# Prompt attention for pairs of heads on halves of the TensorE array, with a feature-major result kept on chip

**Profiler page.** One profiled execution on the slowest core, in us unless ns is written; L12 is line 12 of the kernel. 1 busy time (PEld: TensorE's weight loads), 2 busy tenths in 40 slices (PEclk: granted clock), 3 DMA queues, 4 the chain that ended last, 5 costly groups with the idle time before them and its releaser, 6 DMA issues. The chain is left out here.

```text
span 2535.2 us, 32455 instructions
## 1 busy us (share of the span) xinstructions
PE 2072.4 (82%) x9999; PEld 1344.6 (53%) x10000; DVE 976.3 (39%) x2516; ACT 566.6 (22%) x1292; POOL 118.7 (5%) x174
## 2 busy tenths in 40 slices
PE   7899999688566762999977999999499739999991
PEld 4454555355354552878866777877445314444440
DVE  1221222122188884044434555555233413333334
ACT  1111111211122220022214565555211101111110
POOL 0000000000000001000000000000000030000004
PEclk9999999899766655699997799999799869999996
DMA  7111111444300003322315433322333516775226
GB/s 258 50 45 39 43 50 45 150 141 160 126 11 21 21 22 51 101 67 88 88 49 168 162 113 107 103 99 91 115 101 101 190 34 232 280 260 197 89 83 228
DMA packets 180897, 277.29 MB, mean 109 GB/s; under 512 B 42284, under 2 KB 147532, under 8 KB 180284
## 3 DMA queue, kind: packets, MB, share of 16 engines
q1 hardware_dynamic: 167500, 203.59, 25.3%
q0 software_dynamic: 8704, 55.85, 6.1%
q10 hardware_dynamic: 4608, 16.78, 1.6%
HBM read 226.59 MB, written 78.95 MB: 121 GB/s over the span
## 5 line engine op out<-in xcount | busy, mean ns | idle before, releaser
L218 PE MATMUL p_acc<-p_w,p_hT 128*128 128x384 f32 (+2 forms) x1152 | 419.9, 527 | 27.2 <-DVE p_hT L276 27.2
L218 PEld LDWEIGHTS p_acc<-p_w,p_hT 128*128 128x128 f32 x1152 | 223.1, 194 | 222.5 <-issue 146.0
L2226 PE MATMUL m_hid<-m_w,m_xT 128*128 x512 | 237.0, 617 | 13.2 <-DMA m_w<-in_moe_w 10.4
L1023 PE MATMUL pa_sc<-pa_kT,pa_qT 128*128 128x512 f32 (+4 forms) x528 | 197.4, 480 | 1.1 <-ACT pa_qT L1078 1.1
L1048 PE MATMUL pa_op<-pa_v,pa_pT 128*128 128x64 f32 (+1 forms) x1452 | 196.2, 278 | 0.0
L1162 DVE CUSTOM_DVE_ANT_0 pa_p<-pa_sc,pa_mask 128x256 f32<-128x256 f32 (+7 forms) x192 | 117.3, 611 | 195.4 <-PE pa_sc L1023 116.9
L1048 PEld LDWEIGHTS pa_op<-pa_v,pa_pT 128*128 128x128 f32 (+1 forms) x1452 | 184.4, 198 | 11.2 <-issue 10.0
L2226 PEld LDWEIGHTS m_hid<-m_w,m_xT 128*128 128x128 f32 x512 | 97.8, 196 | 133.7 <-issue 133.7
L2170 PE MATMUL m_acc<-m_wo,m_catT 128*128 128x512 f32 (+1 forms) x288 | 134.8, 624 | 9.6 <-DVE m_st L2462 5.8
L1105 ACT ACTIVATE pa_p<-pa_p,pa_nb 128x256 f32<-128x256 f32 (+7 forms) x192 | 126.2, 657 | 73.1 <-DVE pa_nb L1165 72.6
L2607 DVE COPY m_xT<-m_tp 128x512 f32<-128x512 f32 x32 | 22.1, 692 | 297.3 <-PE m_tp L2218 297.3
(11 more groups left out here) (353 smaller groups left out, 2505.4 us busy)
## 6 DMA issues: line engine op xcount, KB each, us to landing
m_w<-in_moe_w SPq DMA_DIRECT2D x48, 1024.0 KB, 9.8
sa_kv<-in_cache_a SPq DMA_DIRECT2D x20, 1536.0 KB
out_a_s<-in_cache_a POOLq DMA_DIRECT2D x8, 3048.0 KB
sc_x<-in_cache_c SPq DMA_DIRECT2D x136, 128.0 KB
tmp_ys<-m_cat ACTq DMA_DIRECT2D x16, 512.0 KB, 2.9
tmp_ys<-m_x ACTq DMA_DIRECT2D x16, 512.0 KB, 3.2
p_w<-in_w_in SPq DMA_DIRECT2D x4, 1536.0 KB, 11.3
p_w<-in_w_in SPq DMA_DIRECT2D x3, 2048.0 KB, 17.1
```

Of the source, the lines that this page charges most:

```text
L218: last = pe.matmul(acc[c % 4][:, 0:cw], hT[:, k, :], w[:, k, c0:c0 + cw], start=k == 0, stop=k == KD - 1)
L1023: last = pe.matmul(sc[u % 2][:, lo:hi], qT[s][:, j, pr, :], kT[x][:, kp, k0 * C + lo:k0 * C + hi], start=True, stop=True)
L2226: last = pe.matmul(hid[s][:, :], xT[:, k, :], w13[:, bass.ds(e % WB * KD + k, 1), :].rearrange("p o n -> p (o n)"), start=k == 0, stop=k = ...
```

**Timings so far.**

| | us |
|---|---|
| median of 3 runs | 2545.53 (2540.66 to 2553.93) |
| span of the profiled execution | 2535.2 |
| own time of the profiled execution | not given apart from its span |
| TensorE busy | 2072.4 (82%) |
| VectorE busy | 976.3 (39%) |
| ScalarE busy | 566.6 (22%) |
| mean granted TensorE clock | 0.878 of full |

**Reference program.**

```python
s = jnp.einsum('bnqgrd,bnkgd->bngrqk', qb, keys) * SCALE
p, lse = masked_softmax(s, mask[None, :, None, None])
o = jnp.einsum('bngrqk,bnkgd->bnqgrd', p.astype(vals.dtype), vals)
```

**Modification.** Two parts. In `prompt_attention` a unit is a pair of heads. For scores the two heads lie on rows 0-63 and 64-127 of the array and write to two banks of `sc`; zeroed halves of `qT` are gone. For values the roles are swapped: v (64 columns) is stationary and the transposed probabilities move, so the result comes out with features on partitions, one head on 0-63 and one on 64-127 of `op`. Chunks beyond the diagonal tile are no longer taken, and the compressed job has one chunk of 64. Scores go in blocks of 512 and are masked block by block and head by head; the fills hold up to four transposes each, across both heads, and go to ScalarE and VectorE in turn, starting with ScalarE in every unit. Since a query is now a column, its factor (1 / sum, times the sigmoid gate in group C) is written 64 wide, transposed by TensorE (`shares`), copied by ScalarE and multiplied in by VectorE (`out`), which adds the three branches into a `catT` kept on chip. Masks are loaded once, and queries once for A and once for C in each tile; the loops of the mix's tiles are written out.

In `mix_and_experts` the prompt tiles of w_o read that `catT`; only the 256 columns of group B are loaded and transposed (two instead of eight transposes). The gates remain for the sample tile. To make room, `wo` lies in the buffers of the experts' weights (`big`), so that only expert 0 is loaded before the last w_o matmul and experts 1 and 2 after it; several smaller buffers are shared. Rows of w_o for group C are loaded in the order of the pairs, in two transfers.

```diff
+    LAG, PAIRS, NT = 2, 3, PT
+    UA, UJ = len(jobs) * PAIRS, len(jobs)
+    sizes = [P, HD, P, P]
+    units = []
+    for n in range(NT):
+        for ji, job in enumerate(jobs):
+            first, number = job[5][n]
+            if ji == 1:
+                first, number = 0, 1
+            elif number > n + 1 - first:
+                number = n + 1 - first
+            for pr in range(PAIRS):
+                units.append((n, ji, pr, first, number))
...
+            total = 2 * units[u][4]
+            for lo in range(0, total, 4):
+                of_unit[u].append((len(fills), lo, min(lo + 4, total)))
+                fills.append("dve" if lo % 8 else "act")
...
+        catT = t["catT"] = keep.enter_context(nc.sbuf_tensor("catT", [P, KD, SEQ], F32))
...
+        mask = [sb(f"mask{ji}", [P, w]) for ji, w in enumerate((SEQ, 120, SEQ, CWIN + P))]
...
+        p = [[sb(f"p{s}{j}", [P, SEQ]) for j in range(2)] for s in range(3)]
+        pT = [sb(f"pT{s}", [P, 2 * NT, P]) for s in range(2)]
...
+        sc = [[ps(f"sc{s}{j}", [P, 512]) for j in range(2)] for s in range(2)]
...
+                    if x == 0:
+                        sp.dma_start(mask[0][:, :], jobs[0][2](NT - 1, 0, NT)).then_inc(const_in, 16)
+                        sp.dma_start(zg[:, :, :], t["zr"][0:SEQ, Z_G:Z_W].rearrange("(n p) c -> p n c", p=P)
+                                     ).then_inc(const_in, 16)
+                        sp.dma_start(mask[1][:, :], t["mask_cmp"][:, 16:136]).then_inc(const_in, 16)
+                        sp.dma_start(mask[2][:, :], jobs[2][2](NT - 1, 0, NT)).then_inc(const_in, 16)
+                        sp.dma_start(mask[3][:, :], jobs[3][2](NT - 1, NT - 1 - CWIN // P, CWIN // P + 1)
+                                     ).then_inc(const_in, 16)
...
+                    for b, (lo, hi) in enumerate(blocks[u]):
+                        B = block0[u] + b
+                        after(pe, masked, 2 * (B - 1))
+                        for j in range(2):
+                            r = slice(HD * j, HD * j + HD)
+                            last = pe.matmul(sc[B % 2][j][:, 0:hi - lo], qT[y][n % 2][r, pr, :],
+                                             kT[ji][r, two[j][2], first * C + lo:first * C + hi], start=True, stop=True)
+                        last.then_inc(scored, 1)
...
+                def transposes(u):
+                    n, ji, pr, first, number = units[u]
+                    C = sizes[ji]
+                    for f, lo, hi in of_unit[u]:
+                        taken(pe, f - 2)
+                        after(pe, exped, 2 * u + 1 + (hi > number))
+                        for i in range(lo, hi):
+                            j, c = divmod(i, number)
+                            last = pe.transpose(tp[f % 2][0:C, i - lo, :], p[u % 3][j][:, c * C:(c + 1) * C], ident[:, :])
+                        last.then_inc(filled, 1)
...
+                    for c in range(number):
+                        for j in range(2):
+                            vc = two[j][3]
+                            last = pe.matmul(op[J % 2][HD * j:HD * j + HD, pr * P:(pr + 1) * P],
+                                             v[ji][0:C, first + c, vc * HD:vc * HD + HD],
+                                             pT[u % 2][0:C, j * number + c, :], start=c == 0, stop=c == number - 1)
...
+                def shares(u):
+                    J = job_of(u)
+                    f = of_job[J]
+                    taken(pe, f - 2)
+                    pe.wait_ge(rec, REC * (J + 1))
+                    for pr in range(PAIRS):
+                        last = pe.transpose(tp[f % 2][:, pr, :], rw[J % 2][:, 2 * pr:2 * pr + 2, :].rearrange(
+                            "p j d -> p (j d)"), ident[:, :])
+                    last.then_inc(filled, 1)
...
+                for s in range(STEPS):
+                    if s < NU:
+                        scores(s)
+                    if s in queries_at:
+                        queries(*queries_at[s])
+                    if 0 <= s - LAG < NU:
+                        transposes(s - LAG)
+                    if 0 <= s - LAG - 1 < NU:
+                        values(s - LAG - 1)
+                    if is_last(s - LAG - 2):
+                        shares(s - LAG - 2)
...
+                    for b, (lo, hi) in enumerate(blocks[u]):
+                        B = block0[u] + b
+                        dve.wait_ge(scored, B + 1)
+                        for j in range(2):
+                            dve.tensor_tensor_reduce(p[u % 3][j][:, lo:hi], sc[B % 2][j][:, 0:hi - lo],
+                                                     mask[ji][:, at + lo:at + hi], 1.0, -3e38, ALU.add, ALU.max,
+                                                     mx[:, u % 3, b, j:j + 1]).then_inc(masked, 1)
+                    dve.wait_ge(masked, 2 * block0[u + 1])
+                    top = mx[:, u % 3, 0, :]
+                    if len(blocks[u]) == 2:
+                        dve.tensor_tensor(top, mx[:, u % 3, 0, :], mx[:, u % 3, 1, :], ALU.max).then_inc(most, 1)
+                        two_blocks += 1
+                        dve.wait_ge(most, two_blocks)
+                    if pr == 0:
+                        after(dve, exped, 2 * PAIRS * (J - 2))
+                        dve.sem_inc(settled, 1)
+                    dve.tensor_scalar(nb[:, J % 3, pr, :], top, -SCALE, None, ALU.mult).then_inc(bias, 1)
...
+                    if ji:
+                        gate = zg[:, n, :].rearrange("p (g r b) -> p r g b", g=GC, b=3)[:, :, :, ji - 1]
+                        four = [P, PAIRS, 2, HD]
+                        dve.tensor_tensor(rw[s2][:, :, :].rearrange("p (r j) d -> p r j d", j=2),
+                                          rl[:, s2, 0, :, :].unsqueeze(3).to_broadcast(four),
+                                          gate.unsqueeze(3).to_broadcast(four), ALU.mult).then_inc(rec, 1)
...
+                    if ji > 1:
+                        dve.wait_ge(drawn, 2 + (n * 2 + ji - 2))
+                        dve.tensor_tensor(part[:, :, :], src, rs[J % 2][:, :, :], ALU.mult).then_inc(done, 1)
+                        dve.wait_ge(done, J + 1)
+                        dve.tensor_tensor(dst, dst, part[:, :, :], ALU.add).then_inc(drawn, 1)
...
+                for s in range(STEPS):
+                    if s < NU:
+                        mask_scores(s)
+                    if 0 <= s - LAG < NU:
+                        transposed(s - LAG)
+                    if is_last(s - LAG):
+                        weights(s - LAG)
+                    if is_last(s - LAG - 3):
+                        out(s - LAG - 3)
...
+        wo = pairs_of[:, WB * 6 - KD:WB * 6, :]
...
-                for e in range(WB):
+                load_expert(0)
+                sp.wait_ge(pe_s.sem, pe_s.at(PT, 2))
+                for e in range(1, WB):
                     load_expert(e)
                 tile(PT, N_DEC, 0)
...
-                        last = pe.transpose(tp[:, k, 0:T], cat[0:T, k * P:(k + 1) * P], ident[0:T, 0:T])
+                        for k in range(KD):
+                            last = pe.transpose(tp[:, k, 0:T], cat[0:T, k * P:(k + 1) * P], ident[0:T, 0:T])
+                    else:
+                        pe.wait_ge(ob_in[i % 2], 16 * (i // 2 + 1))
+                        for k in range(2):
+                            last = pe.transpose(tp[:, k, :], ob[i % 2][:, k * P:(k + 1) * P], ident[:, :])
...
+                        cats = catT[:, k, 0:T] if T < P else allT[:, k, i * P:(i + 1) * P]
+                        last = pe.matmul(acc[0:T, lo:lo + 512], cats, wo[:, k, lo:lo + 512],
```

More of the change, by code:

```diff
@@ new lines, in values @@
+                def values(u):
+                    n, ji, pr, first, number = units[u]
+                    C, J = sizes[ji], job_of(u)
+                    if pr == 0:
+                        after(pe, done, J - 1)
+                    for f, _, _ in of_unit[u]:
+                        taken(pe, f)
+                    two = heads(u)
+                    for c in range(number):
[4 more added lines that the diff above has]
+                                             pT[u % 2][0:C, j * number + c, :], start=c == 0, stop=c == number - 1)
+                    last.then_inc(summed, 1)
```

616 lines of the change are left out of this document (268 added, 348 removed).

**Predicted.** TensorE was taken to bound the wide tiles of prompt attention; attention 286 + 25 + 29 + 20 = 360 us (-95), small parts +5 - 2 - 5, net -97, giving 2448.5 us in a range of 2395 to 2525.

**After the run.** The edit saved 4.2% of the run time.

The changed kernel takes **2438.87 us** (median of 4 runs, 2424.35 to 2448.44) where the kernel before took 2543.1 beside it (2534.72 to 2553.93): ratio 0.9578, 95% interval 0.954 to 0.9615. Forecast were 2448.5 in a range of 2395 to 2525. The profiled execution took 2436.45 with a span of 2434.4, 100.8 less than the 2535.2 of before.

The account below looks back on a forecast made before the run.

Parts of the forecast that it names:

- Overlap of halves: Prompt attention on TensorE: two heads on array halves run at once; a pair's scores over 512 keys 0.86 us, not 1.72.
- Rival (a): Prompt attention scores: row halves don't overlap, column halves do; attention 390 us, kernel 2480; chance 0.14.
- Rival (b): Prompt attention scores and values: each half runs in turn; attention 460 us, total 2549, no change; chance 0.06.
- coupling: Prompt attention: three nearly equal engines waiting in program order cost 0 to 20%, taken as 10% of 286, +29 us.
- TensorE's sum: 270: Prompt attention: TensorE's scores 80, transposes 88, values 73 and changes of array shape 29 us, at 2.4 GHz.
- VectorE 275 and ScalarE 256: Prompt attention: work in us forecast for these two engines after the change, within 8% of TensorE's.
- The 286: Prompt attention: largest engine time of each query tile, ScalarE, then VectorE, then TensorE, summed to 286 us.
- The new wait: Pairs with 7 or 8 chunks: last transposes wait for VectorE's copy behind all masking; 7.7 us at 8 chunks; twelve units, +25.
- Clock: First three query tiles: three dips of TensorE to 1.2 GHz, taken as +20 us, from 0 to 60.
- Rival (c): Prompt attention: slower through a lower clock; at a lasting 0.6 the kernel takes 2593 us, at 0.5 2683; chance 0.08.
- Setup: Before the first transpose: masks, both query tiles and gates loaded once, 1.4 MB at 248 GB/s, +5 us.
- Small parts: Outside attention's main work: loads +5, last store's landing -2, mix -5 us; later expert weight loads 0, up to +5.

Follow-up runs that it names:

- e1: Changed kernel with each score matmul contracting over all 128 rows, so a pair's two heads take turns (for time only): 2461.5 us, ratio 0.9655.
- e3: Changed kernel with scores over all 128 rows and values head by head, so no two heads overlap (for time only): 2496.5 us, ratio 0.9793.
- e4: Changed kernel with GpSimd's first transfer of the sample cache waiting again for the first pass of prompt attention: 2427.0 us, ratio 0.9508.
- e2: Changed kernel with a pair's value matmuls run head by head instead of alternating by chunk: 2469.7 us, ratio 0.968.
- e8: Changed kernel, two-block units copying the second fill between masks, units over four chunks running earlier values between second and third fills: 2425.8 us, ratio 0.9499.
- e10: Changed kernel with share-row transposes directly ahead of the unit's own transposes, saving one change of array shape per pass: 2437.1 us, ratio 0.9529.

**Why the prediction was right, and where its sizes were off.**

**Overlap of halves: right, both kinds.** Row halves, which no row showed before, run at the price that the earlier trace rows gave for column halves: 1.99 us for a pair over 1024 keys. Rival (a) was priced at +30 us for attention and e1 measured 32.1 when it was made true, so its chance was the only thing in doubt. Rival (b) was priced at 460 us for attention; e3 takes 413. Its TensorE is in records for 391.7 where the rival had 411, and 21 us are left for stall, coupling and clock where it had 49.

**TensorE's sum: 270, should have been 286.** The load queue of TensorE in the changed kernel in one step of the last tile: values, share transposes, scores, transposes:

```profile
1656.14 1.73 PEld L1007 LDWEIGHTS pa_op<-pa_pT,pa_v 128*64 128x64 f32 x32 [0.17 <-issue]
...
1658.03 0.31 PEld L1019 LDWEIGHTS pa_tp<-pa_ident,pa_rw 128*128 128x128 f32 x3 [0.17 <-issue]
1658.51 0.30 PEld L981 LDWEIGHTS pa_sc<-pa_kT,pa_qT 64*128 64x128 f32 x4 [0.17 <-issue]
...
1658.88 0.86 PEld L993 LDWEIGHTS pa_tp<-pa_ident,pa_p 128*128 128x128 f32 x8
```

A change to values, to the share transposes or to scores leaves the queue empty for 0.17 us, and one from scores to transposes for 0.07 (1658.81 to 1658.88), where the prediction read 0.1 for all out of the earlier trace rows. The share transposes also add a fourth change in 32 of the 96 steps, which it didn't count. So 224 x 0.17 + 96 x 0.07 = 45 us, an estimate, not 29. TensorE's records, 308 us less the 14 of the clock, come to 294, near the new sum. The Trainium skill (TensorEngine Tiling (Array Packing), Key Properties) has the engine drain at a change of mode, and the trace agrees with its 0.17; the 48 that the prediction worked out beside it from the fixed latency was the better number.

**VectorE 275 and ScalarE 256: 48 and 43 too much** (227 and 213 in records). Both were priced as if the read of an accumulator stood behind its instruction. In the trace it runs beside the next one: masks of 512 columns start 0.61 apart where 0.73 was used, exponentials of 1024 columns 1.14 apart where 1.33 was used. For 264 masks and 192 exponentials that is 32 of the 48 and 36 of the 43. So "three engines within 8%" was wrong: TensorE leads by some 60 us. The 286 that the prediction added up tile by tile is right by luck: TensorE was priced 16 too low and the other two too high.

**The new wait: right in kind, wrong in count, near in size partly by luck.** The step with a wide unit's masks and a wide unit's transposes takes 7.43 (forecast 7.7). It isn't quite the step that was priced. Its values are those of a pair with 5 chunks (20 records, 1.25 us, where 1.8 was counted) and its masks are cheaper by 0.12 each. Against that, its first mask starts 2.02 behind the scores (1645.81 to 1647.83) where 1.06 was counted, because VectorE is still at the work of the pass's end (L1179, to 1647.91), which the prediction called free. And scores and masks belong to unit s and transposes to unit s - 2, so in a pass of three pairs only the third has both wide: its neighbours' scores stand 4.88 (1640.93 to 1645.81) and 5.27 apart (1653.24 to 1658.51). The prediction charged all twelve. What it lacked is the second wait, on ScalarE's copy (23.0 us). The two roughly cancel: in place of 25 + 29 for wait and coupling, 342.6 less 14 of clock less 286 of TensorE's own work leaves 43.

**Clock: 14 for 20.** One long dip, not three. Rival (c) was never near: the stage's mean is 0.96.
Sum: 286 + 43 + 14 = 343, against 286 + 25 + 29 + 20 = 360. The total was nearer than its parts.

**Setup: +5 forecast, +15.1 measured.** The +5 for the masks came out (e4 leaves 5.2), but as 7.0 of later start less 1.8 of shorter transposes. The missed step is one that isn't in the list: the change also rewrites GpSimd's wait, and for the first transfer the new form waits for nothing. It was in the diff, on one line, and it costs 9.9.

**Small parts: right, as far as they can be read.** Mix -5.0 (forecast -5), though the same code takes 219.5 to 224.4 in the table above, so this is known to some 5 us; last store -1.9 (the next stage starts 1.34 behind the end of the last VectorE operation, 3.27 before; forecast -2). The gates of all tiles are not beside the key transposes but between the first scores and the first mask: TensorE stands 2.73 us there (1370.05, behind VectorE), which lies in the 342.6. The expert weights that now load later cost nothing, as taken: TensorE's wait in front of the first expert row is 42.36 us for 42.42:

```profile
1964.06 1.94 PE L2245 MATMUL m_tp<-m_ident,m_oc 128*128 128x128 f32 x8 [42.36 <-issue]
```

**What to carry to other kernels.**

Two matmuls of half the array's rows or columns cost about one if they are neighbours in program order (that the order matters was tried for columns only); then count every change of shape and add its price (0.07 to 0.17 us here), and look for the next engine by spacing of starts, not by summing records. In a pipeline with a lag, list which unit each engine works on in the same step before charging a wait to every unit, and give a standing TensorE the work whose inputs are long there, instead of making the late copy earlier. Read each rewritten wait for its first value: a count of zero moves a large transfer into the loads.

**What was not expected of the hardware.**

- The order alone decides the overlap of column halves: the same 32 value records take 1.90 us alternating and 3.26 us head by head.
- The lower clock level came in a stretch in which TensorE is in records for all of the time (22.00 of 22.00 us), and its extent differs between kernels that differ little: 0.91 over the units in e2, 0.98 in e3 which has more work. Differences of 5 us in this stage can't be read without the clock beside them, as e8 and e10 show. What starts or ends a dip is open.
- 3.5 MB of memory-to-memory copies inside the units cost nothing that can be seen (342.6 in both), and 9.9 us where TensorE waits for loads.
